# A gated recurrence whose last two f jobs and four q jobs are made by seven block products

## The edit

The third and fourth f job and all four q jobs (six jobs) are made by seven products. On TensorE each job is split into its first three products and its last four; the last four of a job are issued after the first three of the next one, and the first value job is split around the last four of the last q job. On VectorE, four sums of weight blocks are added ahead of each of the six jobs and two additions behind it, and four sums of the row blocks once. The sums of the last q job stand behind the scans, the two differences and the joining of the first q job. The rescaling of x, which stood at the end of the layer before, stands behind the sums for the first two fast jobs. ScalarE copies the middle products and the corner of each job out of its bank, and applies Sigmoid and Silu in place on the joined result; the corner of the first q job is copied ahead of the logarithm.

```diff
--- before.py
+++ after.py
@@ -562,6 +562,11 @@
         hms = small[:, 96:112]
         hdec = hg(KD, NCH)
 
+        hg_form = hv.rearrange("p j d -> p (j d)").rearrange("p (f k c) -> p f k c", f=4, c=P)
+        hg_slots = [quarters_of(v, FORMS) for v in (
+            hst_low.rearrange("p m c v -> p (m c v)"), hst_low.rearrange("p m c v -> p (m c v)")[:, FORMS * quarter_n:],
+            hgs.rearrange("p k t -> p (k t)"), hkt.rearrange("p j d -> p (j d)"))]
+
         def hst(m):
             return (hst_low if m < 4 else hst_high)[:, m % 4, :, :]
 
@@ -653,19 +658,26 @@
                 return [(d0[0], d0[1][:2]), d1, d2]
             return [d1, d2]
 
+        def hg_jobs():
+
+            return plan["hg_f"][2:] + plan["hg_q"]
+
         fast_stages = [(1, l) for l in range(L1)] + [(2, l) for l in range(L2)]
         fast_jobs, fast_units, form_slots, form_before, parts_of, parts_before = [], [], [], [], [], []
         for stack, l in fast_stages:
             last = stack == 2 and l >= FAST_FROM
             groups = [(fast_up(stack, l), last_slots if last else first_slots if stack == 1 else second_slots),
                       (fast_down(stack, l), last_slots if last else cond_slots)]
+            if (stack, l) == (2, 0):
+                groups.append((hg_jobs(), hg_slots))
             if (stack, l) == (2, 1):
                 groups.append((plan["ml_out"][1:3], ml_slots))
             for made, slots in groups:
                 seen = [] if slots is not last_slots or made == fast_up(stack, l) else seen
                 for job in made:
-                    back = 2 if last else 1
-                    parts_of.append(more_kept if last and len(fast_jobs) % 2 else kept[:, :])
+                    wide = last or slots is hg_slots
+                    back = 2 if wide else 1
+                    parts_of.append(more_kept if wide and len(fast_jobs) % 2 else kept[:, :])
                     parts_before.append(fast_jobs[-back] if len(fast_jobs) >= back else None)
                     fast_jobs.append(job)
                     for unit, _, _ in job[1]:
@@ -686,12 +698,16 @@
                 eng.wait_ge(s.unit_used, before + 1)
 
         def tform_no(stack, l, u=None):
-            return 3 * (4 * fast_stages.index((stack, l)) + (0 if u is None else u + 1)
-                        + (2 if stack == 2 and l >= FAST_FROM else 0))
+            mixers = (0, 1, 3, 3)[l] if stack == 2 else 0
+            return 3 * (4 * fast_stages.index((stack, l)) + (0 if u is None else u + 1) + mixers)
+
+        def hg_tform_no():
+
+            return 3 * 4 * fast_stages.index((2, 1))
 
         def ml_tform_no(u):
 
-            return 3 * (4 * fast_stages.index((2, FAST_FROM)) + u)
+            return 3 * (4 * fast_stages.index((2, FAST_FROM)) + 1 + u)
 
         def corners(unit, kt):
 
@@ -1666,8 +1682,19 @@
             glu(2, 0, plan["pw2"], 2)
 
 
-            heads(plan["hg_f"] + plan["hg_q"], "mean", glu_jobs(2, 0)[2], 1)
+            heads(plan["hg_f"][:2], "mean", glu_jobs(2, 0)[2], 1)
             hg_v, hg_g = plan["hg_v"], plan["hg_g"]
+            over_h = (h[:, :, :], hg_form, hg_tform_no())
+            held = None
+            for job in hg_jobs():
+                first_products(job, 0, *over_h)
+                if held:
+                    last_products(held, 0, *over_h)
+                held = job
+            first_values = parts(hg_v[0], h_tile, tokens=True)
+            fill(first_values, KD)
+            last_products(held, 0, *over_h)
+            fill(first_values)
 
             def turn_keys():
 
@@ -1742,7 +1769,6 @@
                     mm = pe.transpose(quad(M[b])[:, q, :], hot[:, b, q, :], ident[:, :])
                 mm.then_inc(s.ht_ready, 1)
 
-            run(hg_v[0], h_tile, tokens=True)
             turn_keys()
             run(hg_v[1], h_tile, tokens=True)
             chunk_scores()
@@ -2414,19 +2440,48 @@
             layer_x(glu_jobs(2, 0)[2], 1, 1, False)
 
 
-            for i, job in enumerate(plan["hg_f"]):
-                out_of(job, hk[:, 2 * i:2 * i + 2, :], ACT.Sigmoid)
+            f, q = plan["hg_f"], plan["hg_q"]
+
+            def joined(job, tiles, func):
+
+                read_out(act, job)
+                act.activation(tiles, tiles, func).then_inc(s.sg_ready, 1)
+
+            def keys(i):
+
+                return hk[:, 2 * i:2 * i + 2, :]
+
+            def queries(i):
+
+                return hq[:, 2 * i:2 * i + 2, :]
+
+            for i in range(2):
+                out_of(f[i], keys(i), ACT.Sigmoid)
+            keep_mid(f[2])
+            keep_mid(f[3])
+            keep_corner(f[2])
+            joined(f[2], keys(2), ACT.Sigmoid)
+            keep_mid(q[0])
+            keep_corner(f[3])
+            joined(f[3], keys(3), ACT.Sigmoid)
+            keep_mid(q[1])
+            keep_corner(q[0])
             act.wait_ge(s.b_ready, 1)
             act.activation(hb, hk, ACT.Ln).then_inc(s.e_ready, 1)
-            for i, job in enumerate(plan["hg_q"]):
-                if i == 2:
-                    act.wait_ge(s.b_ready, 2)
-                    act.activation(hqs, he, ACT.Exp).then_inc(s.e_ready, 1)
-                    act.activation(hks, he, ACT.Exp, scale=-1.0).then_inc(s.e_ready, 1)
-                    act.activation(t1[:, :, :], hb, ACT.Exp).then_inc(s.e_ready, 1)
-                    act.wait_ge(s.b_ready, 3)
-                    act.activation(t2[:, :, :], t2[:, :, :], ACT.Exp).then_inc(s.e_ready, 1)
-                out_of(job, hq[:, 2 * i:2 * i + 2, :], ACT.Silu)
+            keep_mid(q[2])
+            keep_corner(q[1])
+            act.wait_ge(s.b_ready, 2)
+            act.activation(hqs, he, ACT.Exp).then_inc(s.e_ready, 1)
+            act.activation(hks, he, ACT.Exp, scale=-1.0).then_inc(s.e_ready, 1)
+            keep_mid(q[3])
+            keep_corner(q[2])
+            act.activation(t1[:, :, :], hb, ACT.Exp).then_inc(s.e_ready, 1)
+            act.wait_ge(s.b_ready, 3)
+            act.activation(t2[:, :, :], t2[:, :, :], ACT.Exp).then_inc(s.e_ready, 1)
+            for i in range(3):
+                joined(q[i], queries(i), ACT.Silu)
+            keep_corner(q[3])
+            joined(q[3], queries(3), ACT.Silu)
             out_of(plan["hg_v"][0], hv[:, :, 0:UC])
             for b in range(4):
                 act.wait_ge(s.kd_turned, b + 1)
@@ -3152,7 +3207,7 @@
                 else:
                     post_norm(downs, 1, 2 * l + 1)
                 ada_finish(l if stack == 1 else l + 2)
-                if stack == 2:
+                if stack == 2 and l > 0:
                     rescale_x(2 * l + 1)
 
             def branch_out(name, ns, n):
@@ -3565,15 +3620,49 @@
             glu(2, 0)
 
 
-            step(vec.memset(hsc, 0.0))
-            for i, job in enumerate(plan["hg_f"]):
-                read_out(vec, job)
+            f, q = plan["hg_f"], plan["hg_q"]
+
+            def hg_weights(job):
+
+                for unit, _, kt in job[1]:
+                    weight_forms(unit, kt)
+
+            def bounded(i, signal=None):
+
                 for k in (2 * i, 2 * i + 1):
                     ins = vec.tensor_scalar(hk[:, k, :], hk[:, k, :], lb[:, 1, k:k + 1], lb[:, 0, k:k + 1], ALU.mult,
                                             ALU.add)
-                    if k < KD - 1:
+                    if signal and k % 2:
+                        ins.then_inc(signal, 1)
+                    else:
                         step(ins)
-            ins.then_inc(s.b_ready, 1)
+
+            def join_keys(i):
+
+                join_tiles(f[i], hk[:, 2 * i:2 * i + 2, :])
+
+            def join_queries(i):
+
+                join_tiles(q[i], hq[:, 2 * i:2 * i + 2, :])
+
+            hg_weights(f[2])
+            vec.wait_ge(s.h_ready, due(s.h_ready, 0) + 2 * KD)
+            row_forms(h[:, :, :], hg_form)
+            hg_weights(f[3])
+            rescale_x(1)
+            for i in range(2):
+                read_out(vec, f[i])
+                bounded(i)
+            step(vec.memset(hsc, 0.0))
+            hg_weights(q[0])
+            join_keys(2)
+            vec.wait_ge(s.sg_ready, due(s.sg_ready))
+            bounded(2)
+            hg_weights(q[1])
+            join_keys(3)
+            vec.wait_ge(s.sg_ready, due(s.sg_ready))
+            bounded(3, s.b_ready)
+            hg_weights(q[2])
             vec.wait_ge(s.e_ready, 1)
             step(vec.tensor_scalar(hk, hk, -1.0, 1.0, ALU.mult, ALU.add))
             for k in range(KD):
@@ -3588,6 +3677,9 @@
                               ALU.subtract).then_inc(s.b_ready, 1)
             vec.tensor_tensor(chunks(t2[:, :, :]), chunks(hb)[:, :, HG_CHUNK - 1:].to_broadcast(shape), chunks(hb),
                               ALU.subtract).then_inc(s.b_ready, 1)
+            join_queries(0)
+            hg_weights(q[3])
+            join_queries(1)
             vec.wait_ge(s.e_ready, 3)
             step(vec.tensor_tensor(hks, hks, hk, ALU.mult))
             vec.wait_ge(s.e_ready, 4)
```

(5 more changed lines are left out.)

## The computation

```python
def hgrn2_layer(h, lower_bound, w_in, norm_g, w_out):
    proj = h @ w_in
    q_pre, f_pre, i_val, g_out = jnp.split(proj, [HGRN_FDIM, 2 * HGRN_FDIM, 2 * HGRN_FDIM + D_MODEL], axis=-1)
    q = jax.nn.silu(q_pre)
    f = lb + (1.0 - lb) * jax.nn.sigmoid(f_pre)
    k = 1.0 - f
    o = hgrn2_chunked(heads(q), heads(k), heads(i_val), heads(jnp.log(f)))
    ...

def hgrn2_chunked(q, k, v, log_f):
    b = jnp.cumsum(log_f, axis=2)                  # inside each chunk
    b_ref = b[:, :, C // 2 - 1:C // 2]
    scores = jnp.einsum('nbthd,nbshd->nbhts', q * jnp.exp(b - b_ref), k * jnp.exp(b_ref - b))
    ...
    q_dec = q * jnp.exp(b)
    k_dec = k * jnp.exp(b_last[:, :, None] - b)
    ...
```

## Where the time went without the edit

| | us |
|---|---|
| median of 3 runs | 2409.48 (2408.38 to 2410.89) |
| the profiled execution's own time | 2409.31 |
| its span in the trace | 2407.6 |
| TensorE matmul busy | 2388.5 (99%) |
| VectorE busy | 1606.2 (67%) |
| ScalarE busy | 715.6 (30%) |
| TensorE, in 1240 to 1300 us | busy 60.0 of 60.0, granted clock 1.00 |
| VectorE, in 1240 to 1300 us | busy 22.6 of 60.0 |

### Its profile

The page is one execution under the profiler, slowest core; times in us unless marked ns, Lnnn a source line. Parts: engine busy times, 40 slices in busy tenths (PEclk is TensorE's granted clock), DMA queues, the critical chain, the costliest instruction groups (busy, mean ns, idle before and its releaser), DMA issues.

```text
span 2407.6 us, 41649 instructions
## 1 busy us (share of the span) xinstructions
PE 2388.5 (99%) x17292; PEld 2180.3 (91%) x17292; DVE 1606.2 (67%) x3273; ACT 715.6 (30%) x1440; POOL 154.9 (6%) x268
## 2 busy tenths in 40 slices
PE   9999999999999999999999999999999999999998
PEld 7879999987899998999998899898899999889998
DVE  6653887566289847688744389954477984328983
ACT  3442211144312121433132233223433331444321
POOL 2000110000021000001000032011000000000000
PEclk9999999999999999999999999999999999999999
DMA  7935985474399746589454399744335555335442
GB/s 217 243 89 175 340 307 197 140 192 123 106 328 316 249 150 189 186 313 309 160 172 139 106 336 318 242 149 123 107 116 164 165 169 167 119 103 172 162 164 97
DMA packets 403271, 458.38 MB, mean 190 GB/s; under 512 B 50751, under 2 KB 374776, under 8 KB 403084
## 3 DMA queue, kind: packets, MB, share of 16 engines
q1 hardware_dynamic: 370098, 340.53, 45.1%
q0 software_dynamic: 29936, 112.73, 12.8%
q10 hardware_dynamic: 3050, 2.46, 0.4%
HBM read 451.48 MB, written 1.29 MB: 188 GB/s over the span
## 4 chain that ended last, share of the span: by engine, by line
PE 94%; DVE 3%; DMA 1%; issue 1%; ACT 0%; POOL 0%; DVEq 0%; POOLq 0%
PE job_bank L1006 38%; PE job_bank L1082 28%; PE job_bank L1061 11%; PE mix_bank L1061 4%; PE job_bank L1551 4%; PE mix_bank L1498 1%; PE job_bank L1526 1%; PE mix_bank L1470 1%; DVE sb_arena L2952 1%; PE mix_bank L1512 1%; PE mix_bank L1037 0%; PE mix_bank L1842 0%; PE job_bank L1274 0%; DVE sb_arena L2996 0%; PE mix_bank L1617 0%
## 5 line engine op out<-in xcount | busy, mean ns | idle before, releaser
L1006 PE MATMUL job_bank<-sb_h,sb_ring 128*128 128x256 f32 x3616 | 807.1, 380 | 0.8 <-DVE sb_h L3230 0.8
L1006 PEld LDWEIGHTS job_bank<-sb_h,sb_ring 128*128 128x128 f32 x3616 | 674.5, 189 | 99.3 <-issue 8.1
L2952 DVE SCALAR_TENSOR_TENSOR sb_arena<-sb_arena,sb_c_act 128x512 f32<-128x512 f32 x336 | 253.0, 753 | 10.6
L3059 DVE SCALAR_TENSOR_TENSOR sb_arena<-sb_arena,sb_par 128x256 f32<-128x256 f32 x440 | 204.0, 505 | 9.2 <-ACT sb_arena L2107 5.3
L1061 PE MATMUL job_bank<-sb_h,sb_ring 128*128 128x128 f32 x1600 | 184.1, 275 | 1.4 <-ACT sb_h L2410 1.4
L1061 PEld LDWEIGHTS job_bank<-sb_h,sb_ring 128*128 128x128 f32 x1600 | 181.3, 192 | 1.8 <-issue 1.6
L1082 PE MATMUL job_bank<-sb_t,sb_ring 128*128 128x128 f32 x1248 | 165.5, 275 | 0.0
L2107 ACT ACTIVATE sb_arena<-sb_arena,sb_par 128x256 f32<-128x256 f32 x220 | 120.2, 593 | 119.3 <-DVE sb_arena L3027 118.1
L1082 PE MATMUL job_bank<-sb_h,sb_ring 128*128 128x128 f32 x1152 | 152.8, 276 | 0.0
L1082 PEld LDWEIGHTS job_bank<-sb_t,sb_ring 128*128 128x128 f32 x1248 | 152.2, 192 | 0.0
L1082 PE MATMUL job_bank<-sb_arena,sb_ring 128*128 128x128 f32 x1216 | 151.9, 275 | 0.0
(11 more groups left out here) (511 smaller groups left out, 3266.7 us busy)
## 6 DMA issues: line engine op xcount, KB each, us to landing
sb_arena<-in_ada_w POOLq DMA_DIRECT2D x96, 1024.0 KB, 7.4
sb_ring<-in_ffn_w_up SPq DMA_DIRECT2D x88, 1024.0 KB, 5.2
sb_ring<-in_w_up SPq DMA_DIRECT2D x44, 1024.0 KB, 7.3
sb_ring<-in_ffn_w_down SPq DMA_DIRECT2D x32, 1024.0 KB, 5.1
sb_ring<-in_w_in SPq DMA_DIRECT2D x24, 1024.0 KB, 5.9
sb_ring<-in_w_down SPq DMA_DIRECT2D x16, 1024.0 KB, 5.2
sb_ring<-in_hg_w_in SPq DMA_DIRECT2D x16, 1024.0 KB, 5.5
sb_ring<-in_ml_w_up SPq DMA_DIRECT2D x16, 1024.0 KB, 5.4
```

The costliest lines, as they stand in the source:

```text
L1006: mm = pe.matmul(o, st, mv, start=(k0 + k == 0 and t == 0), stop=(k0 + k == kn - 1), skip_group_check=True)
L2952: ins = vec.scalar_tensor_tensor(out=o, in0=w, scalar=col, in1=o, op0=ALU.mult, op1=ALU.add)
L3059: ins = vec.scalar_tensor_tensor(out=o, in0=fraw[:, i % 2, v, j:j + T], scalar=pcol(column, (l * FFN_TAPS + j) * width + c), in1=o, op0=AL ...
```

## A guess before measuring

The prediction took TensorE to set the time: 2409.5 us, less 4.0 for six seven-product jobs, plus 9.0 of waiting for the last q job's weight sums, gave 2414.5 us, with a range of 2410.0 to 2418.0 us.

## Measured

About level: a run takes 0.28% more time than it did.

The changed kernel takes 2416.28 us (median of 9 runs, 2415.62 to 2416.73) against 2409.27 us for the kernel before beside it: ratio 1.0028, 95% interval 1.002 to 1.0037. It is slower by 7.0 us. The profiled execution spans 2415.0 us.

A forecast was written before the change was run, and what follows sets the result against it.

The forecast's parts named there:

- the three outcomes: Whole kernel's time: faster by over 0.2% had chance 0.10, within 0.2% 0.38, slower by over 0.2% 0.52.
- TensorE is the bound, and only what it does or waits for counts: In this stretch TensorE is busy without a gap; shortening its work shortens the kernel, making it wait lengthens it.
- The six seven-product jobs save 4.0 us: On TensorE, a whole job takes 6.93 us and a seven-product job 6.26 us; six jobs save 4.0 us.
- The last q job's weight sums come too late and TensorE stands still for 9.0 us: At the last q job's second product, TensorE arrives near 1270.4 us, the sum at 1279.4 us: about 9.0 us wait.
- 16.2 us: From first q job's end: corner 0.7, table load 1.28, logarithm through second difference 12.4, join 1.0, weight sum 0.7, small latencies.
- That it is the sums alone: At the last q job, only its weight sums were named as late; having them ready removes the wait, giving 2405.5 us.
- one way to a faster kernel: Scans early enough that the last q job's sums are ready: no wait, 2405.5 us; faster by over 0.2% had chance 0.10.
- Nothing else is added: 2409.5 - 4.0 + 9.0 = 2414.5 us: For the whole kernel, only the six jobs' saving of 4.0 us and the 9.0 us wait change the time: 2414.5 us.

## Review

### Why the prediction was right, and where it fell short

The changed kernel is 7.0 us slower (2416.28 against 2409.27 us), 0.28%, the likeliest of the three outcomes that had been given chances (0.52 for slower by over 0.2%). The main cause is that TensorE stood still for 8.61 us, waiting for weight sums that VectorE made too late.

**TensorE is the bound, and only what it does or waits for counts.** Right. All of the loss lies between the third f job and the turning of the keys, 56.26 us instead of 48.35. Nothing behind it gave time back, as forecast: from there to the end it is 1117.5 us where it was 1117.6.

**The six seven-product jobs save 4.0 us.** Right. With nothing in their way, that is with the last q job's weight sums and the first q job's join put ahead of the scans, the kernel took 2406.01 us against 2409.84 for the one before, 3.8 us less. In the traces a whole job took 6.91 us from its start to the next one's and a seven-product job 7 x 0.894 = 6.26. Leaving out one product in eight saves 9.4% of the time, not an eighth, because two matmuls of 128 columns took longer here than one of 256: the trace keeps two records of each matmul, and a record of 128 columns took 0.112 us (0.894 / 8), one of 256 columns 0.216 us (6.91 / 32).

**The last q job's weight sums come too late and TensorE stands still for 9.0 us.** Right, and this is the main cause: the trace shows one idle stretch of 8.61 us ahead of that job's second product, ended by the first of those sums. VectorE makes them behind the scans, the differences and one join; the scans wait for the logarithm, which ScalarE does not begin until it has copied the first q job's corner, so that the whole chain begins its table load at 1263.26 us where it had been 1256.32. From the end of the first q job on TensorE to the end of the first sum the forecast counted 16.2 us; it is 15.9 (1262.66 to 1278.52). With the work of the chain itself unchanged and only the sums and the first q job's join put ahead of the scans, where VectorE waited 4.70 us for the logarithm anyway, the kernel turns from 7.0 us slower to 3.8 us faster.

**That it is the sums alone.** This was read too narrowly. The forecast saw one way to a faster kernel: the last q job's sums ready in time, 2405.5 us. That time was nearly reached (2406.01 us), but only with more than the sums. With just these sums ahead of the scans the kernel took 2414.94 us: TensorE got two products (1.8 us) further and then stood still for 6.80 us, because the third q job's middle products could not be copied out of their bank before the first q job's join, also behind the scans, had freed the buffer that both use. Two things that TensorE needed stood behind the same chain, and in the changed kernel both were done at the same time (1278.51 and 1278.52 us); the one that TensorE asked for first hid the other.

**Nothing else is added: 2409.5 - 4.0 + 9.0 = 2414.5 us.** A term was missing, the clock after the wait; the range (2410.0 to 2418.0) was wide enough to hold the result without it. During the wait the granted clock went from 1.00 to 0.50, from 2.4 to 1.2 GHz, and the four products after it took 6.63 us instead of 3.58. With TensorE kept busy through the same wait by matmuls whose result nobody reads they took 3.68 us, at a clock of 1.00, and the way from the last q job's first product to the keys shrank by 2.96 us; by the runs' times that kernel, 2414.5 us, lost 4.7 us against the kernel before (2409.84) instead of 7.0. The wait itself put the second product off by 8.8 us where 9.0 was forecast. The sum is -3.9 + 8.8 + 3.0 = 7.9 us; the stretch grew by 7.9 us, the measured times by 7.0. The difference lies ahead of the stretch, which began 0.47 us earlier in the profiled execution, and within the spread of the runs: with the same work ahead of it, the stretch began between 1241.22 and 1242.08 us in the changed kernel and its three variants.

The trace of the kernel before could not show the clock's fall in this stretch, since TensorE never waited in it; only at its very end, in 2400 to 2407 us, where TensorE was busy for 0.44 us of 7.00, does it show a granted clock of 0.63. The Trainium skill names the fall: its page "TensorE: Matmul & The Clock Gate", section "The HAM clock gate (the "warmup" mystery)", says that an idle array is gated to 1.2 GHz and that activity releases it to 2.4 GHz. The traces agree, with a granted clock of 1.00 before, 0.50 after the wait, and 1.00 again from 1285.2 us, when TensorE had worked without a gap since 1278.58. The same page of the Trainium skill says in "Loop structure matters more than you think" that copies out of PSUM by VectorE do not slow TensorE's clock when the next matmuls follow at once. The trace agrees: with the join and the sums ahead of the scans VectorE was busy for 18.00 of 20.00 us beside TensorE, two joins out of PSUM among it, and the clock stayed at 1.00.

What was not tried: the first q job's join ahead of the scans without the sums, and putting the logarithm ahead of the first q job's corner on ScalarE. In the changed kernel f was complete at 1259.15 us and ScalarE had nothing to do from 1259.78 us until that corner, so the table load at 1263.26 could have started some 3.5 us earlier; that is an estimate from this trace, and less than half of the wait.

### What to carry to other kernels

When a method moves work from the bottleneck to an engine that is mostly idle, the share of idle time says nothing: lay out that engine's order and ask at each hand-over when the bottleneck will come to it. Work that is needed soon must not stand in program order behind a long chain that itself waits for a third engine; the gap in which that chain is awaited is the place for it. When the trace names one releaser of a wait, look for what else the same chain holds (here a buffer) before expecting the whole wait back, and price a TensorE wait of 7 to 9 us at more than its length (about 3 us more for the clock in the two waits seen here).

### What the runs showed of the hardware that was not expected

The clock's fall cost about 3 us on top of either wait: 8.61 us of TensorE standing still cost 3.0 us more afterwards (6.63 instead of 3.58 us for four products), and a wait of 6.80 us, in the kernel with the sums alone ahead of the scans, cost 2.8 us more (6.40 us for four products, 1278.84 to 1285.24). How the cost depends on the length of a wait these two do not show. Matmuls with no use, 8.37 us of them into a bank that nobody reads, kept the clock at 1.00.
